# Letting the two token tiles pass each layer norm one behind the other in a two-block transformer kernel

### Which function is being tuned?

```python
def _layernorm(x, g, b):
    xf = x.astype(jnp.float32)
    mu = jnp.mean(xf, -1, keepdims=True)
    xc = xf - mu
    var = jnp.mean(xc * xc, -1, keepdims=True)
    y = xc * lax.rsqrt(var + LN_EPS) * g.astype(jnp.float32) + b.astype(jnp.float32)
    return y.astype(x.dtype)
...
def _swiglu(x, w_in, w_out):
    gate, up = jnp.split(x @ w_in, 2, axis=-1)
    return (jax.nn.silu(gate) * up) @ w_out
...
def first_block(x, ffn1_w_in, ffn1_w_out, ln1_g, ln1_b, w_mix_in, gate_bias, diff_lambda,
...
    for l in range(DEPTH):
        x = _layernorm(DEEPNORM_ALPHA * x + FFN_RES * _swiglu(x, ffn1_w_in[l], ffn1_w_out[l]),
                       ln1_g[l], ln1_b[l])
        mix = _hybrid_mixer(x, l, w_mix_in[l], gate_bias[l], diff_lambda[l], diff_subln_g[l],
...
        x = _layernorm(DEEPNORM_ALPHA * x + mix, ln2_g[l], ln2_b[l])
        x = _layernorm(DEEPNORM_ALPHA * x + FFN_RES * _swiglu(x, ffn2_w_in[l], ffn2_w_out[l]),
                       ln3_g[l], ln3_b[l])
    return x
```

### What does the change do?

The last unit of each FFN is written out by tile: all gate and up products of tile 0, the earlier unit's down products of tile 0, its transposes, three chunks of gate and up products of tile 1, the last unit's down products of tile 0, and then the rest of tile 1 with the two transposes of x's first tile between its down products. The mixer's output product does the same with its chunks 2 to 7. The norm is done tile by tile: a tile's sum comes out of the addition, its square sum from ScalarE, and its scale by two column halves; a turned tile occupies all k for 128 tokens (`TileTurn`), where one turned quarter of the columns held both tiles before. The next block's first four chunks are multiplied with tile 0, then tile 1 is transposed, then the four chunks are multiplied with tile 1. The gap's twelve sums are cut into two halves of six. VectorE does all weight splits, with those of the last unit and of the next block put between the steps of the norms. At the end of the last layer the second block's first square sum waits for its own tile only.

```diff
+        def await_k(self, pe, k, tiles):
+            if k % 4 == 0:
+                pe.wait_ge(feat_split, self.value(2 * tiles[-1] + k // 4))
...
+        def parts(self, t, half):
+            return [part[:, 4 * half:4 * half + 4, t * P:(t + 1) * P] for part in xT]
+
+        def pe(self, pe, t, half):
+            for kk in range(4):
+                k = 4 * half + kk
+                ins = pe.transpose(ps[:, self.bank(t, half), kk * P:(kk + 1) * P], x[:, t, k * P:(k + 1) * P], ident)
+            ins.then_inc(feat_turned, 1)
+
+        def act(self, act, t, half):
+            act.wait_ge(feat_turned, self.value(2 * t + half))
+            nc.scalar.copy(self.parts(t, half)[0], view_bank(self.bank(t, half), 4, P)).then_inc(feat_rounded, 1)
+
+        def dve(self, dve, t, half):
+            dve.wait_ge(feat_rounded, self.value(2 * t + half))
+            hi_part, lo_part = self.parts(t, half)
+            nc.vector.tensor_tensor(lo_part, view_bank(self.bank(t, half), 4, P), hi_part, ALU.subtract).then_inc(feat_split, 1)
...
+            if before is None:
+                gate_up(0, None)
+            else:
+                for c in range(4):
+                    self.chunk_products(pe, 0, None, c, (0,))
+                before.turn_second(pe)
+                for c in range(4):
+                    self.chunk_products(pe, 0, None, c, (1,))
...
+            def last():
+                u = self.units - 1
+                for c in range(4):
+                    ins = self.chunk_products(pe, u, None, c, (0,))
+                ins.then_inc(up_ready, 1)
+                for c in range(2):
+                    self.down_tile(pe, u - 1, c, 0, None)
+                self.turn_tile(pe, u, 0, None)
+                for c in range(3):
+                    self.chunk_products(pe, u, None, c, (1,))
+                for c in range(2):
+                    ins = self.down_tile(pe, u, c, 0, None)
+                ins.then_inc(acc_ready, 1)
+                self.chunk_products(pe, u, None, 3, (1,))
+                for c in range(2):
+                    self.down_tile(pe, u - 1, c, 1, None)
+                self.turn_tile(pe, u, 1, None)
+                if self.gap is not None:
+                    self.gap.pe(pe, 0)
+                self.down_tile(pe, u, 0, 1, None)
+                norm.turn(pe, 0, 0)
+                self.down_tile(pe, u, 1, 1, None)
+                norm.turn(pe, 0, 1)
+            self.pairs_of_units(pe, unit, last)
+
...
+            def last():
+                u = self.units - 1
+                act.wait_ge(up_ready, self.nth)
+                self.silu(act, u, 0)
+                self.round_hidden(act, u, 0, None)
+                ticks(self.G[u][0:3], None)
+                act.wait_ge(used, self.G[u][3].used)
+                self.silu(act, u, 1)
+                norm.square(act, 0)
+                ticks(self.G[u][3:], None)
+                self.round_hidden(act, u, 1, None)
+                ticks(self.Dn[u - 1], None)
+                norm.round(act, 0)
+                norm.square(act, 1)
+                ticks(self.Dn[u], None)
+                norm.round(act, 1)
+            self.pairs_of_units(act, unit, last)
+
+        def gated(self, dve, u, t, i):
...
+            def last():
+                u = self.units - 1
+                self.gated(dve, u, 0, None)
+                self.split_hidden(dve, u, 0, None)
+                ticks(self.G[u][0:3], None)
+                norm.add(dve, 0)
+                self.gated(dve, u, 1, None)
+                norm.center(dve, 0)
+                norm.variance(dve, 0)
+                self.split_hidden(dve, u, 1, None)
+                ticks(self.G[u][3:], None)
+                norm.scale_tile(dve, 0)
+                norm.split(dve, 0, 0)
+                norm.add(dve, 1)
+                norm.split(dve, 0, 1)
+                ticks(self.Dn[u - 1][0:1], None)
+                norm.variance(dve, 1)
+                norm.center(dve, 1)
+                ticks(self.Dn[u - 1][1:], None)
+                norm.scale_tile(dve, 1)
+                norm.split(dve, 1, 0)
+                norm.split(dve, 1, 1)
+                if self.gap is not None:
+                    self.gap.dve(dve)
+                ticks(self.Dn[u], None)
+            self.pairs_of_units(dve, unit, last)
+
...
+            nc.vector.scalar_tensor_tensor(out=x[:, t, :], in0=acc, scalar=self.r, in1=x[:, t, :], op0=ALU.mult, op1=ALU.add, accum_out=small[:, 24 + t:25 + t])
+            dve.drain()
+            nc.vector.tensor_scalar(small[:, 26 + t:27 + t], small[:, 24 + t:25 + t], -1.0 / D, None, ALU.mult).then_inc(ln_added, 1)
+
+        def center(self, dve, t):
+            if t == 0:
+                dve.wait_ge(norm_par, (self.number + 1) * 32)
+            dve.drain()
+            nc.vector.scalar_tensor_tensor(out=merged[:, t, :], in0=x[:, t, :], scalar=small[:, 26 + t:27 + t], in1=ln_par[:, 0, :], op0=ALU.add, op1=ALU.mult)
+
+        def variance(self, dve, t):
+            dve.wait_ge(ln_squared, self.nth(t))
+            nc.vector.tensor_scalar(small[:, 30 + t:31 + t], small[:, 28 + t:29 + t], 1.0 / D, LN_EPS, ALU.mult, ALU.add).then_inc(pow_asked, 1)
+
+        def scale_tile(self, dve, t):
+            dve.drain()
+            dve.wait_ge(pow_done, self.first_power + t + 1)
+            for half in range(2):
+                c = slice(half * D // 2, (half + 1) * D // 2)
+                nc.vector.scalar_tensor_tensor(out=x[:, t, c], in0=merged[:, t, c], scalar=small[:, 32 + t:33 + t], in1=ln_par[:, 1, c],
+                                               op0=ALU.mult, op1=ALU.add).then_inc(ln_done, 1)
...
+        def turn_second(self, pe):
+            self.turn(pe, 1, 0)
             if self.gap is not None:
-                self.gap.dve(dve)
-            self.source.dve_tail(dve)
...
+        def pe(self, pe, before, norm):
             diff, stick, scan = self.diff, self.stick, self.scan
+            for t in range(TT):
+                if t:
+                    before.turn_second(pe)
+                for c in range(4):
+                    for half in range(2):
+                        self.proj_a[0].pe(pe, c, half, (t,))
             for n, (b, c) in enumerate(self.grid(self.proj_a)):
...
-            self.out.pe(pe, (2, 3))
-            self.out.pe(pe, range(4, 8), (0,)).then_inc(acc_ready, 1)
-            self.out.pe(pe, range(4, 8), (1,))
-
-        def act(self, act):
+            self.out.pe(pe, range(2, 8), (0,)).then_inc(acc_ready, 1)
+            self.out.pe(pe, range(2, 7), (1,))
+            norm.turn(pe, 0, 0)
+            self.out.pe(pe, (7,), (1,))
+            norm.turn(pe, 0, 1)
...
                 tick_dve(dve, ch)
             self.out.second.dve(dve)
-            for ch in self.out.chunks[2:4]:
+            norm.add(dve, 0)
+            norm.center(dve, 0)
+            norm.variance(dve, 0)
+            norm.scale_tile(dve, 0)
+            tick_dve(dve, self.out.chunks[2])
+            norm.split(dve, 0, 0)
+            tick_dve(dve, self.out.chunks[3])
+            norm.add(dve, 1)
+            norm.split(dve, 0, 1)
+            tick_dve(dve, self.out.chunks[4])
+            norm.variance(dve, 1)
+            norm.center(dve, 1)
+            tick_dve(dve, self.out.chunks[5])
+            norm.scale_tile(dve, 1)
+            norm.split(dve, 1, 0)
+            norm.split(dve, 1, 1)
+            for ch in self.out.chunks[6:]:
                 tick_dve(dve, ch)
...
```

More of the change, by code:

```diff
@@ L312, in dve, with __init__, value, await_k @@
             nc.vector.tensor_tensor(self.dst[1][:, k, :], view_bank(bank, 2, TOK), self.dst[0][:, k, :], ALU.subtract).then_inc(feat_split, 1)
+    class TileTurn:
+        def __init__(self):
+            self.number = plan.turns
+            plan.turns += 1
+        def value(self, n):
+            return 4 * self.number + n + 1
+        def await_k(self, pe, k, tiles):
+            if k % 4 == 0:
+                pe.wait_ge(feat_split, self.value(2 * tiles[-1] + k // 4))
+        def bank(self, t, half):
+            return 2 * t + half
+        def parts(self, t, half):
[12 more added lines that the diff above has]
+            nc.vector.tensor_tensor(lo_part, view_bank(self.bank(t, half), 4, P), hi_part, ALU.subtract).then_inc(feat_split, 1)
     class TurnPair:
@@ L363, in done, with await_k @@
             return self.chunks[-1].used
-        def await_k(self, pe, k):
-            if self.gate is not None and k % 2 == 0:
-                pe.wait_ge(feat_split, self.gate.value(k // 2))
+        def await_k(self, pe, k, tiles):
+            if self.gate is not None:
+                self.gate.await_k(pe, k, tiles)
         def pe(self, pe, c, half, tiles=(0, 1)):
@@ L384, in pe @@
                     k = c * self.ks + j
-                    self.await_k(pe, k)
+                    self.await_k(pe, k, tiles)
                     for t in tiles:
@@ L467, in all_units, with pairs_of_units @@
                     unit(u, None)
```

(209 more changed lines are left out.)

103 lines of the change are left out of this document (30 added, 73 removed).

### Where does the old version spend its time?

One profiled execution on the slowest core, in us unless ns is written; L12 is line 12 of the kernel. 1 busy time (PEld: TensorE's weight loads), 2 busy tenths in 40 slices (PEclk: granted clock), 3 DMA queues, 4 the chain that ended last, 5 costly groups with the idle time before them and its releaser, 6 DMA issues.

```text
span 2330.2 us, 33450 instructions
## 1 busy us (share of the span) xinstructions
PE 2230.8 (96%) x12428; PEld 1889.2 (81%) x12428; DVE 1649.5 (71%) x2123; ACT 1161.5 (50%) x1721; POOL 372.1 (16%) x166
## 2 busy tenths in 40 slices
PE   7998999999989989999999999899979998999999
PEld 6887898878878878877888788788878887887777
DVE  5776676688767767766766788677675736558997
ACT  4443465574444444444555654444444425447775
POOL 2541000000025413511000000154201300000000
PEclk9999999999999999999999999999988968999999
DMA  9764644344657747765544345487632004569996
GB/s 306 230 224 139 207 143 140 110 153 141 203 189 236 226 147 250 236 195 167 163 138 126 124 150 189 153 254 236 202 113 79 3 1 145 178 190 305 360 360 220
DMA packets 320170, 426.93 MB, mean 183 GB/s; under 512 B 28193, under 2 KB 220081, under 8 KB 320033
## 3 DMA queue, kind: packets, MB, share of 16 engines
q1 hardware_dynamic: 315904, 412.45, 55.8%
q0 software_dynamic: 4016, 12.63, 1.8%
q10 hardware_dynamic: 112, 0.04, 0.0%
HBM read 423.97 MB, written 1.05 MB: 182 GB/s over the span
## 4 chain that ended last, share of the span: by engine, by line
PE 89%; DVE 6%; issue 1%; ACT 1%; DVEq 1%; DMA 1%; POOL 0%; SPq 0%; POOLq 0%; ACTq 0%
PE ps L269 20%; PE ps L271 20%; PE ps L270 20%; PE ps L520 10%; PE ps L3397 4%; DVE lo L256 2%; PE ps L302 2%; PE ps L1079 1%; DVE room L1164 1%; PE ps L511 1%; ACT hi L252 1%; DMA raw<-in_w_down 1%; PE ps L1287 1%; PE ps L921 1%; PE ps L2323 1%
## 5 line engine op out<-in xcount | busy, mean ns | idle before, releaser
L256 DVE TENSOR_TENSOR lo<-raw,hi 128x1024 fp32r<-128x1024 f32 x737 | 1026.7, 1411 | 406.8 <-ACT hi L252 400.1
L252 ACT CAST hi<-raw 128x1024 fp32r<-128x1024 f32 x737 | 766.6, 1048 | 633.6 <-PE ps L271 477.3
L269 PE MATMUL ps<-hi,xT_hi 128*128 128x512 f32 (+1 forms) x1408 | 561.1, 398 | 5.5 <-issue 4.9
L271 PE MATMUL ps<-hi,xT_lo 128*128 128x512 f32 (+1 forms) x1408 | 549.4, 390 | 0.0
L270 PE MATMUL ps<-lo,xT_hi 128*128 128x512 f32 (+1 forms) x1408 | 549.1, 390 | 0.0
L269 PEld LDWEIGHTS ps<-hi,xT_hi 128*128 128x128 f32 x1408 | 268.7, 191 | 57.9 <-issue 6.5
L271 PEld LDWEIGHTS ps<-hi,xT_lo 128*128 128x128 f32 x1408 | 267.8, 190 | 56.1
L270 PEld LDWEIGHTS ps<-lo,xT_hi 128*128 128x128 f32 x1408 | 268.4, 191 | 50.8
L696 POOL TENSOR_SCALAR room<-room,vecs 128x1536 f32<-128x1536 f32 x28 | 133.8, 4778 | 234.6 <-DMA room<-in_w_ada 234.6
L269 PE MATMUL ps<-xT_hi,hi 128*128 128x256 f32 (+1 forms) x560 | 163.5, 292 | 0.0
L271 PE MATMUL ps<-xT_hi,lo 128*128 128x256 f32 (+1 forms) x560 | 158.2, 282 | 0.0
(11 more groups left out here) (535 smaller groups left out, 3191.7 us busy)
## 6 DMA issues: line engine op xcount, KB each, us to landing
raw<-in_w_mix_in SPq DMA_DIRECT2D x368, 256.0 KB, 2.9
raw<-in_ffn_w_in SPq DMA_DIRECT2D x352, 256.0 KB, 3.4
raw<-in_ffn_w_out SPq DMA_DIRECT2D x176, 256.0 KB, 3.0
raw<-in_w_gate SPq DMA_DIRECT2D x128, 256.0 KB, 4.9
raw<-in_w_up SPq DMA_DIRECT2D x128, 256.0 KB, 6.9
raw<-in_w_down SPq DMA_DIRECT2D x128, 256.0 KB, 5.1
room<-in_w_ada SPq DMA_DIRECT2D x32, 768.0 KB, 6.3
raw<-in_w_branch SPq DMA_DIRECT2D x96, 256.0 KB, 3.0
```

Source lines behind the costliest of these rows:

```text
L252: nc.scalar.copy(hi[c.hi_slot][:, 0:c.cols], raw[c.slot][:, 0:c.cols]).then_inc(rounded, 1)
L256: nc.vector.tensor_tensor(lo[c.slot][:, 0:c.cols], raw[c.slot][:, 0:c.cols], hi[c.hi_slot][:, 0:c.cols], ALU.subtract).then_inc(split, 1)
L269: pe.matmul(out, a[0], b[0], start=start, stop=False)
L271: return pe.matmul(out, a[1], b[0], start=False, stop=stop)
```

### What were the times without the change?

| | before |
|---|---|
| time, median of 3 runs (lowest to highest) | 2329.94 us (2328.66 to 2331.46) |
| the profiled execution: its own time; its span | 2331.94 us; 2330.2 us |
| PE busy | 2230.8 us, 96% of the span |
| DVE busy | 1649.5 us, 71% |
| ACT busy | 1161.5 us, 50% |
| POOL busy | 372.1 us, 16% |
| granted TensorE clock, mean | 0.967 |
| chain that ended last | PE 89%, DVE 6% |

### What did the forecast say?

TensorE, busy for 96% of the span, was taken as the bound. Savings of 33 us of waits, 11 us of tails and 2 us at the last norm, less 14 us of stops, gave -32 us: 2298 us, range 2284 to 2315.

### Did it help?

New time over old: 0.9873, so faster.

The changed kernel takes 2300.74 us (median of 4 runs, 2300.22 to 2301.01) beside 2330.01 us for the kernel before on the same chip: 0.9873 of it, 95% interval 0.9861 to 0.9886, 29 us less.

What follows compares the result with a forecast made beforehand.

Steps and rivals of the forecast that it cites:

- The first step: Waits at the norms that can go: 24.2 us over five transposed norms, 9.2 us for the hidden split, 33 us.
- The second step: Slow tails behind waits: some 2 us of products at each of two FFN norms, 7 us of VectorE-paced transposes.
- The third step: At the norms, the next block's third and fourth weight chunks come late: 2 to 3 us each, some 14 us.
- The fourth step: At the last norm, which still ends in a serial chain: 2 us more gained.
- The way to the other side: Interleaved weight splits starve TensorE by 10 us at each of six norms, its clock falls: about 2345 us; slower 0.04.

### Why was the prediction right?

The prediction was 2298 us, between 2284 and 2315; the kernel takes 2300.74 us.

**The main cause** is that TensorE now has products to do while VectorE passes a tile through the layer norm. It shows in the runs: with the norm by tile kept and both product orders put back, the kernel took 2352.85 us; with only the last unit by tile 2337.12 us, with only the next block's first chunks by tile 2319.42 us, with both 2300.74 us. The rival, that the norm itself became shorter, is ruled out: the norm by tile, with what else the change keeps, is by itself 23 us slower than the joint norm of before. The traces of the kernel with both orders put back show three things that lengthen it: the second tile's addition stands in VectorE's queue behind the first tile's steps (at the first norm 210.28 us, where the kernel before added at 208.15 us), half of the modulation's sums moved from the middle of TensorE's wait to behind it, and at the mixer's norms two weight splits of 1.22 us stand between the second tile's steps. The change pays 23 us and takes back 52 us.

**The first step, that about 33 us of waits can go** (24.2 us for the normalised x, 9.2 us for the hidden split), held: after the change 0.5 us is left of the first and nothing of the second.

**The second step, that each wait has a slow tail**, held, and 11 us was about its size: 2 us of slow products at each of two norms and 7 us for slow transposes were forecast, and TensorE's busy time fell by 12.4 us for the same 12428 instructions. The cause given for the transposes was wrong, though: they were said to be paced by VectorE, which scales x by quarters. In the kernel before, the 16 transposes at the first norm run without a gap from 214.71 to 218.04 us, 0.21 us each, and VectorE is always ahead of them (its last quarter is done at 217.04 us, the last four transposes start at 217.33 us); it is the granted clock that is low, 0.51 in this window:

```profile
214.71:219.00 4.29, 4.29 (x19) 4.04 (x19) 4.17 (x9) 2.33 (x4) 0.52 (x1) 0.51 0.00 0
```

In the changed kernel four of them take 0.43 us (213.55 to 213.98 us), half as long each. The granted clock in the norms' windows went from 0.84 and 0.86 to 1.00: after the change TensorE stops there for 0.2 to 1.74 us at a time and keeps the upper level, while with the next block's order put back a stop of 6.27 us is followed by a window at 0.56, that is near 1.2 GHz, half of the full 2.4 GHz. The Trainium skill, "TensorE: Matmul & The Clock Gate", in "Part 1: The HAM clock gate", says that the array's clock is either of these two levels and falls when the engine has been idle; the trace agrees, with products 0.43 us apart behind that stop and 0.227 us apart at the full clock.

**The third step, that late weight splits would take back some 14 us**, was too high for the cause that it named. Behind the five norms that feed another stage, TensorE's stops add up to 0.93 + 2.92 + 0.90 + 0.92 + 2.91 = 8.6 us; 6.7 us of them are for the third or fourth weight chunk, as forecast, and 1.9 us, at the mixer's norms, for the low part of the second tile's turned x. Another 1.74 + 1.47 = 3.2 us, about 15 us behind the first norm of each layer, was not foreseen. GpSimd scales x for 5.38 us before it asks for the mixer's lambda row; the row takes 6.2 us to come; VectorE waits for it (5.15 us) with the next weight splits behind it. In the kernel before, this wait was there too (4.41 us) and cost nothing, since TensorE came to the first of these chunks at 237.6 us, some 6 us later than the 231.3 us of now:

```profile
229.88 0.29 DVE L991 TENSOR_TENSOR room<-vecs 128x128 f32<-128x128 f32 x1 [4.41 <-DMA vecs<-in_diff_lambda]
```

With that one transfer asked for before the scaling the kernel took 2296.88 us, 3.9 us less, and both stops were gone. The Trainium skill, "PSUM — Partial Sum Buffer", in "Engine vs sequencer instructions", says that VectorE's queue is strictly first in, first out; the trace agrees, for the splits that follow the waiting operation began only at 229.98 us, and at 225.29 us when it no longer waited.

**The fourth step, 2 us at the last norm beside its 2.3 us wait**, was too high: 2.8 us came there in all, some 0.5 us beside the wait. The serial chain from the last addition to the second block's modulation is as long as before; TensorE waits 10.7 us behind it where it waited 11.0 us.

In sum: forecast -33 - 11 - 2 + 14 = -32 us, measured -31.0 us of span in the profiled executions and -29 us in the timed runs. That the sum came so close is in part luck: the tails gave 1.4 us more than forecast, the stops for splits, the turned x and the row took 11.8 us and not 14 us, the last norm gave 1.5 us less, and 2.7 us of new stops elsewhere, 1.7 us of them one wait in the second block, were not in the sum. The way to the other side that was named, 10 us of starvation at each norm, did not come about: the longest stop for a split is 1.74 us.

**What the expectations of the experiments had wrong.** Putting back the next block's order was expected to cost 27 us and cost 36 us, since the lower clock behind a stop of over 6 us was counted as "a little more": at the first norm the transposes, the sums and 12 products lost about 1.0 + 1.2 + 2.4 = 4.6 us to it, and over the whole execution TensorE was busy for 15.7 us more than in the changed kernel. And that the norm by tile would be neutral by itself was wrong by 23 us. No run separates how much of these 23 us is the place of the sums and how much the order of VectorE's steps; but the mixer's norms, which have no sums, became 3.3 and 3.8 us longer too, beside 2.6, 5.5 and 6.8 us at the three norms that have them and are transposed.

### What carries over to other kernels?

Where a serial step between two stages stops the engine that bounds the kernel, cut the step by tile and put the other tile's products of both stages beside it; the cut alone made the step longer here, and paid only through the products that fill it. Count the stop with what the clock takes behind it, and expect that a stage which begins earlier meets waits that used to be hidden: here a small transfer behind a long GpSimd operation. What stands behind a waiting instruction in an engine's queue waits too, so a transfer that such an instruction needs should be asked for ahead of long work on the engine that asks.

### What did the runs show of the hardware that was not expected?

Whether the clock falls did not follow from the length of one stop. At the norms of the changed kernel TensorE stopped for 0.9 to 1.74 us at a time, and the granted clock stayed at 1.00 in those windows. With the last unit's order alone put back, a stop of 1.81 us ahead of 235.12 us was followed by slow products, and so were two of 0.59 and 0.73 us ahead of 849.81 and 851.96 us, with half of the modulation's sums ahead of the first stop and eight transposes between the two (granted clock 0.65 and 0.58 in these windows):

```profile
235.12:240.00 4.88, 4.88 (x14) 3.90 (x15) 4.88 (x5) 4.37 (x6) 0.00 (x0) 0.65 0.73 278
849.81:858.00 8.19, 7.46 (x23) 5.60 (x24) 6.04 (x10) 4.30 (x6) 0.55 (x1) 0.58 0.19 61
```

Of the stops of 2.3 us in the kernel before, those in layer 0 were followed by slow down products (24 in 7.36 and 7.25 us) and those in layer 1 were not (5.75 us each), though a unit of the same form stood ahead of each.
